# Zero-padded rows dropped from three small matmul operands

### What is the reference?

```python
# even layer, native sparse attention: 4 compressed blocks of 64 tokens, 8 heads, 2 groups
k_cmp = nsa_compress(kc, cmp_pos[0], cmp_w1[0], cmp_w2[0])        # 4 keys per group
v_cmp = nsa_compress(vc, cmp_pos[1], cmp_w1[1], cmp_w2[1])
p_cmp = masked_softmax(s, dist >= 0)
o_cmp = jnp.einsum('bghqn,bngd->bqghd', p_cmp.astype(v_cmp.dtype), v_cmp)     # n = 4
...
# odd layer, latent attention: 16 heads, NOPE = 128, ROPE = 64
k_pe = rope(kpe[:, :, None, :], pos)[:, :, 0]                      # shared by all heads
s = (jnp.einsum('bqhd,bkhd->bhqk', qnb, k_nope)                    # d = 128
     + jnp.einsum('bqhd,bkd->bhqk', qpb, k_pe)).astype(jnp.float32) * scale   # d = 64
```

### Which lines change?

The compressed values, their probabilities and the rotary key are allocated without the padding, and nothing is set to zero any more. The rotary key is kept once, with its 64 values in both halves of the rows. The matmul of line 1423 has 4 rows instead of 128; that of line 1351 has 64 rows, 0 to 63 for even heads and 64 to 127 for odd ones.

```diff
-        vcmp = sb("vcmp", [P, NSA_GROUPS, P], into=even)
+        vcmp = sb("vcmp", [NCMP, NSA_GROUPS, P], into=even)
-        pcmpT = sb("pcmpT", [P, SEQ], into=even)
+        pcmpT = sb("pcmpT", [NCMP, SEQ], into=even)
-        qpe, kpe = sb("qpe", [P, MH // 2, SEQ], into=odd), sb("kpe", [P, 2, SEQ], into=odd)
+        qpe, kpe = sb("qpe", [P, MH // 2, SEQ], into=odd), sb("kpe", [P, SEQ], into=odd)
...
-            pool.wait_ge(tile_taken, T_DIL)
-            pool.memset(vcmp[:], 0.0)
-            pool.memset(pcmpT[:], 0.0)
...
-                if k == 1:
-                    pool.tensor_tensor(kpe[:, 0], rt1[:], rt2[:], ADD)
-                out = kpe[:, 1] if k == 1 else qpe[:, k - 2]
+                out = kpe[:] if k == 1 else qpe[:, k - 2]
...
-                    act.activation(pcmpT[0:NCMP], S[0:NCMP, 2, P:P + SEQ], ACT.Copy).then_inc(pt_taken, 1)
+                    act.activation(pcmpT[:], S[0:NCMP, 2, P:P + SEQ], ACT.Copy).then_inc(pt_taken, 1)
...
-                            c = dve.tensor_copy(vcmp[0:NCMP, g], MS[0:NCMP, 0, P * (g + 1):P * (g + 2)])
+                            c = dve.tensor_copy(vcmp[:, g], MS[0:NCMP, 0, P * (g + 1):P * (g + 2)])
...
-            dve.wait_ge(rotated, 1)
-            for b in range(2):
-                dve.memset(kpe[64 * (1 - b):64 * (2 - b), b], 0.0)
...
                 if kind == "mla":
-                    last = score(0, toks(qm[:])[0], toks(km[:])[1], (toks(qpc[:])[0], toks(kpe[:, rot])[1]))
+                    base = slice(64 * rot, 64 * rot + 64)
+                    last = score(0, toks(qm[:])[0], toks(km[:])[1],
+                                 (toks(qpc[base])[0], toks(kpe[base])[1]))
```

### Where does the old version spend its time?

How to read it: one execution, slowest core, us unless ns; L and a number is a source line. 1 busy time by engine, 2 the same in 40 slices (tenths; PEclk the granted TensorE clock), 3 DMA queues, 4 the chain that set the end, 5 groups by cost and what they waited for, 6 DMA issues and landing times.

```text
span 1057.5 us, 21367 instructions
## 1 busy us (share of the span) xinstructions
PE 1026.6 (97%) x7850; PEld 988.8 (94%) x7850; DVE 643.9 (61%) x1291; ACT 467.5 (44%) x691; POOL 165.3 (16%) x210
## 2 busy tenths in 40 slices
PE   8999898899999999999999999999999999999996
PEld 7788898899999889999999999998999999999995
DVE  7644435455547666666666766567666666666663
ACT  6243323343434655554454444573444444443331
POOL 3100001000000000000355421470000000003332
PEclk9999999899999999999999999999999999999998
DMA  8476565455554875445477655466444444445652
GB/s 268 157 230 217 174 192 160 163 175 175 166 173 162 279 244 163 131 149 164 156 250 237 215 193 163 165 193 201 158 159 143 155 155 142 158 156 178 202 180 80
DMA packets 63292, 189.84 MB, mean 180 GB/s; under 512 B 12271, under 2 KB 17443, under 8 KB 63247
## 3 DMA queue, kind: packets, MB, share of 16 engines
q1 hardware_dynamic: 50462, 175.32, 50.5%
q0 software_dynamic: 7312, 8.64, 2.9%
q10 hardware_dynamic: 5472, 5.25, 1.7%
HBM read 181.00 MB, written 8.13 MB: 179 GB/s over the span
## 4 chain that ended last, share of the span: by engine, by line
PE 82%; DMA 8%; DVE 5%; issue 2%; ACT 1%; SPq 1%; ACTq 0%; POOL 0%; POOLq 0%; DVEq 0%
PE banks L1239 22%; PE banks L1240 22%; PE banks L1241 22%; DMA raw<-w_stream_dram 8%; DVE w_hl L705 3%; PE banks L1286 2%; PE banks L1284 2%; PE banks L1285 2%; PE banks L1392 2%; PE banks L1349 2%; PE banks L1380 1%; PE banks L1351 1%; PE banks L1393 1%; DVE hL L855 1%; ACT w_hl L430 1%
## 5 line engine op out<-in xcount | busy, mean ns | idle before, releaser
L705 DVE TENSOR_TENSOR w_hl<-raw,w_hl 128x1024 fp32r<-128x1024 f32 x326 | 407.7, 1256 | 224.0 <-ACT w_hl L430 220.5
L430 ACT ACTIVATE w_hl<-raw 128x1024 fp32r<-128x1024 f32 x326 | 343.0, 1057 | 387.6 <-PE banks L1241 260.2
L1239 PE MATMUL banks<-hH,w_hl 128*128 128x256 f32 x1360 | 394.6, 290 | 7.7 <-DVE qd L715 3.6
L1240 PE MATMUL banks<-hL,w_hl 128*128 128x256 f32 x1360 | 386.0, 284 | 0.0
L1241 PE MATMUL banks<-hH,w_hl 128*128 128x256 f32 x1360 | 385.9, 284 | 0.0
L1239 PEld LDWEIGHTS banks<-hH,w_hl 128*128 128x128 f32 x1360 | 261.9, 193 | 10.2 <-DVE qd L715 4.0
L1240 PEld LDWEIGHTS banks<-hL,w_hl 128*128 128x128 f32 x1360 | 262.0, 193 | 0.4
L1241 PEld LDWEIGHTS banks<-hH,w_hl 128*128 128x128 f32 x1360 | 261.9, 193 | 0.0
L1239 PE MATMUL banks<-mixH,w_hl 128*128 128x256 f32 x448 | 127.7, 285 | 0.6 <-DVE tick L700 0.6
L1241 PE MATMUL banks<-mixH,w_hl 128*128 128x256 f32 x448 | 126.8, 283 | 0.0
L1240 PE MATMUL banks<-mixL,w_hl 128*128 128x256 f32 x448 | 126.8, 283 | 0.0
(11 more groups left out here) (224 smaller groups left out, 1125.2 us busy)
## 6 DMA issues: line engine op xcount, KB each, us to landing
raw<-w_stream_dram SPq DMA_DIRECT2D x326, 512.0 KB, 3.6
bias<-bias_rows ACTq DMA_DIRECT2D x20, 128.0 KB, 2.1
bias_rows<-rows POOLq DMA_DIRECT2D x4, 576.0 KB, 15.3
xT<-x_in_dram SPq DMA_DIRECT2D x8, 256.0 KB, 6.8
xr<-x_in_dram ACTq DMA_DIRECT2D x16, 128.0 KB, 4.5
x_mid<-xr POOLq DMA_DIRECT2D x16, 128.0 KB, 3.5
xr<-x_mid POOLq DMA_DIRECT2D x16, 128.0 KB, 2.4
bias_rows<-rows POOLq DMA_DIRECT2D x4, 384.0 KB, 20.3
```

Source lines behind the costliest of these rows:

```text
L430: act.activation(wH[:, s], raw[:, s], ACT.Copy).then_inc(hi_split, 1)
L705: dve.tensor_tensor(wL[:, s], raw[:, s], wH[:, s].bitcast(f32), SUB).then_inc(lo_split, 1)
L1239: pe.matmul(out, WH, aH, start=start, stop=False)
L1240: pe.matmul(out, WH, aL, start=False, stop=False)
```

### What were the times without the change?

| what | value |
|---|---|
| time, median of 3 | 1052.51 us (1051.88 to 1059.34) |
| profiled execution, its own time | 1059.34 us |
| profiled execution, span | 1057.5 us |
| TensorE matmul busy | 1026.6 us, 97% of the span |
| VectorE busy | 643.9 us, 61% |
| ScalarE busy | 467.5 us, 44% |
| GpSimd busy | 165.3 us, 16% |
| mean granted TensorE clock | 0.989 of full speed |
| line 1351 (rotary part of the scores), 64 passes | 15.7 us busy (9.5 and 6.2) |
| line 1423 (compressed values), 16 passes | 4.8 us busy |

### Did it help?

Run time went up by 1.5%.

The changed kernel took 1069.3 us (median of 5 runs, 1066.44 to 1070.35) against 1052.51 us before. These two medians differ by 16.8 us, a quotient of 1.0160. The recorded ratio is 1.0146, 95% interval 1.0115 to 1.0177; with it 23 executions of the changed kernel are listed, 1061.85 to 1075.19 us, with a median of 1069.65. The changed kernel is slower by 1.5%, and the time lies above the forecast range.

What follows compares the result with a forecast made beforehand. The prediction took TensorE to bound both changed stages. To 1052.5 us it added 80 x 0.135 = 10.8 us, or 7.8 us with 3 us off as already paid, and predicted 1061 us, 0.8% slower, range 1053 to 1066 us.

Steps and rivals of the forecast that it cites:

- TensorE bounds both stages: Sparse and latent attention: TensorE is busy for all of 118.00 and 213.00 us at full clock, so only its own costs count.
- The dropped zero fills and the second rotation result: Work on GpSimd and VectorE, under 1 us each, said to lie beside TensorE's work and bring nothing.
- Fewer rows do not shorten a pass: In the changed matmuls, a pass is as long as its columns or its weight load, and both stay.
- Each change of height: Switches between full-height and short tiles: 64 in latent scores, 16 in compressed values, 80 x 0.135 = 10.8 us in all.
- The rival: 64-row score tiles have weights loaded ahead as now, leaving 1052.5 us; no chance of its own was given.
- The price of one change: 0.135 us a switch, from 0.27 us for going in and out around eight 16-row passes after line 1241.
- The 3 us taken off: Projection pass behind line 1351 shows 0.47 us, not 0.28; if the way out hides there, 16 x 0.19 us come off.

### Why the prediction missed

The main cause of the loss, shown: each change between a weight tile of 128 rows and one of 64 or 4 rows costs TensorE 0.195 us, the mean of going in and coming out. In the trace the next weight load then starts only when the passes in front run out, instead of beside them. That this late start makes up the price is read from the rows; that the price is paid for each change is what the runs show. The edit adds 80 such changes of height, 64 in the scores of the 16 latent heads and 16 in the compressed values of the 8 sparse heads: 15.6 us. With only TensorE's operands shortened and all else as before, the kernel lost the same from the first compressed-value pass to the end of the span (669.7 us against 654.1 before and 669.3 after the change). With the short passes of a latent head put side by side, so that the same passes need two changes instead of four, each head lost 0.39 us instead of 0.78. That order alone, at full height, changed nothing (654.2 us, 13.80 us a head as before).

The forecast was 1061 us, with a range up to 1066; measured were 1069.3. Point by point:

- TensorE bounds both stages, so only its own costs count: right. It is busy through the whole of the 118 us of sparse and the 213 us of latent attention looked at, before and after.
- The dropped zero fills and the second rotation result bring nothing: borne out. The kernel with the short operands that keeps both took 1067.89 us, 1.0121 times the kernel before; the one that drops them took 1069.3 us, 1.0146 times, with overlapping intervals.
- Fewer rows do not shorten a pass: right. Issuing every short score matmul twice added 0.65 us a head, just the 2 x 0.115 + 2 x 0.21 us of full-height passes with these columns. The Trainium skill (TensorEngine Tiling (Array Packing), Theoretical Speedup) gives up to 2x for a small dimension of at most 64; these passes, one short tile at a time, show none of it, and no run here puts two short tiles side by side.
- Each change of height costs time, 80 of them: right in kind and in count. The Trainium skill (TensorEngine Tiling (Array Packing), Key Properties) says that changing the tiling mode drains the engine; the trace agrees, at 0.195 us a change, for 64 rows and for 4.
- The rival, that a 64-row tile gets its weights ahead as a full one does and the time stays at 1052.5 us: not so. At each change the load and its pass carry the same start (738.03 and 738.66 us in the first head), where before the load came 0.1 us or more earlier.
- The price of one change, forecast as 0.135 us: this is the step that failed; it measured 0.195 us. 80 x 0.195 is 15.6, not 10.8 us. The 0.135 was half of the 0.27 us that remained around eight 16-row passes of 8 columns in the kernel before, after eight spacings of 0.114 us had been taken off for the passes. These are their loads:

```profile
380.35 0.96 PEld L1533 LDWEIGHTS banks<-sel,zt 16*128 16x128 f32 x8
```

The loads stand as far apart as the passes, 0.11 us by (0.96 - 0.18) / 7, and in the same trace eight full-height passes of one column, from 578.19 us on, stand 0.11 us apart too. So a pass of so few columns costs the time of a load. By this reading the eight spacings held the one load that a change leaves with no pass to run beside: 0.27 + 0.114 = 0.38 us, close to the 0.39 of two changes between passes of 128 and 256 columns, which hide their loads where the height stays. The reading is worked out from rows; no run varied the columns, and none separates the way in from the way out. The 16-row passes were not the only short ones before, either. Two of 32 rows and 384 columns, at 15.21 us, put the two changes around them at 0.30 us by an estimate (1.40 us from the pass in front to the second one behind, less 2 x 0.23 and 2 x 0.32 us for the passes, the 0.32 scaled from 0.215 for 256 columns). Their loads are short, 0.09 us for 20 columns of weights instead of 0.18.

- The 3 us taken off because the way out of the scores looked partly paid: wrong as well. The projection pass behind the scores shows 0.47 us in place of 0.28, but its record begins while passes ahead of it still run. The two passes in front start at 743.16 and take 0.21 us each, so it could run from 743.58, and the next one came at 743.71, an ordinary 0.12 to 0.13 us later. Nothing was paid yet. After the change the same pair is 0.39 us long and 0.22 us apart.

With 0.195 for 0.135 and without the discount the same sum gives 1052.5 + 15.6 = 1068.1 us; measured were 1069.3.

### What carries over to other kernels?

In a stream that keeps TensorE full, padding a short operand with zeros to full height was the cheaper form where short and full tiles alternate: the zero rows cost no time in the pass, while each change of height cost 0.195 us. Where a short tile can't be avoided, put short passes together, since the price is for each change and not for each pass: 0.39 us a head instead of 0.78 here. When you take a price from an example in the trace, look whether the example's own passes already wait for what you mean to charge, and judge a pass by the distance between starts and not by the length of its record.

### What did the runs show that was not expected?

The price is the same to a hundredth of a microsecond in both places that the change touches: 0.39 us for two changes with 4 rows, in all 8 sparse heads, and 0.78 us for four with 64 rows, in all 16 latent heads, with the rows in the lower or in the upper half. The kernel's time from run to run moves by more than that (1050.07 to 1056.86 us in 13 runs of before), so stretches that TensorE bounds tell such effects better than spans do.

The first compressed-value pass started at 395.4 to 398.0 us in the three traces without the zero fills and at 401.1 to 403.4 us in the three with them. That looks like a gain, but the times do not bear it out. Take the span as 1.8 us less than the time, as in these traces, and the part from that pass on as the trace shows it: in a median execution of each kernel the pass would then start, by this estimate, at 396.4 to 397.4 us with the fills and at 397.0 to 399.6 us without them. What moves the first 400 us from one execution to the next was not followed up.
